# Head tiles of 512 columns by half the rows, with products 512 wide

## The edit

A head tile now holds 512 columns by 512 rows (half of the contraction) instead of 256 columns by 1024 rows. The two tiles together hold the same weights. One bank of 512 columns now belongs to a token tile instead of a column half, and each product is 512 columns wide. Behind a norm, the work goes by quarters: a quarter is one token tile, one head tile (`q`) and one half of it (two channel tiles, six products). The transposes of `q` = 1 stand behind the first quarter of `q` = 0, and those of the second token tile's `q` = 0 behind all of the first token tile. A semaphore (`rows_read`) frees the first head tile's slot. ScalarE's copies out of the banks, the transposes of the feed-forward heads and the layout in memory follow; ScalarE's and VectorE's lists around the norm are as before.

```diff
--- before
+++ after
@@ -207,7 +207,7 @@
     "tiles": {"D": [0, 4], "I": [2, 6, 3, 7], "S": [1, 5], "T": [2, 6], "V": [3], "X": [7], "O": [7, 6]},
     "out": {"S": [0, 1, 2, 6, 7], "T": [0, 1, 2, 6, 7], "V": [3], "X": [0, 1, 2, 6, 7], "O": [0, 1, 2, 6, 7]},
     "out1": {"S": [0, 1, 2], "T": [0, 1, 2], "V": [3], "X": [0, 1, 2], "O": [0, 1, 2]},
-    "norm": {"N": [0, 1, 2, 3]},
+    "norm": {"N": [0, 1, 2, 3], "Y": [0, 1], "W": [2, 3]},
 }
 
 
@@ -251,9 +251,11 @@
 
 def behind_norm(n, heads, closing):
 
-    first, second = [[((n, "xT", tt, q), "N") for q in range(2)] for tt in range(NT)]
-    tiles = [(key, "N") for key in heads]
-    return first + (second + tiles if closing else tiles + second)
+    turned = [((n, "xT", tt, q), "Y") for tt in range(NT) for q in range(2)]
+    tiles = [(key, "W") for key in heads]
+    if closing:
+        return [turned[0], turned[1], tiles[0], turned[2], turned[3], tiles[1]]
+    return [turned[0], tiles[0], turned[1], turned[2], tiles[1], turned[3]]
 
 
 def tail(l, kind):
...
@@ -535,10 +538,14 @@
                     eng.wait_ge(acc_full, (2 * l + (kind == "down") + 1) * PIECES)
                 else:
                     eng.wait_ge(rows_used, l * (3 + FT // 2 - 1) + number + 1 + 3 * (kind == "down"))
-            elif kind == "up":
-                wait_full(eng, (l, "up" if number >= HEAD else "head", number))
+            elif kind == "up" and number < HEAD or name in HEAD_TILES[l]:
+                n = 2 * l + (kind == "up")
+                if number == 0:
+                    eng.wait_ge(rows_read, n + 1)
+                else:
+                    wait_full(eng, (l, "head", 1) if kind == "up" else key)
             else:
-                wait_full(eng, key)
+                wait_full(eng, (l, "up", number) if kind == "up" else key)
 
         def half_tile(i):
             return slice(i * (TILE // 2), (i + 1) * (TILE // 2))
...
@@ -799,21 +806,24 @@
                                   (a_hi[:, k, :], a_lo[:, k, :]), k == 0, k == KT - 1)
                 return mm
 
-            def tokens(b, key, tt, norm=None):
+            def tokens(b, key, tt):
 
                 w = [part.rearrange("p (k c) -> p k c", k=KT) for part in weights(key)]
                 t = slice(tt * P, (tt + 1) * P)
-                tiles = [((a_hi[:, k, t], a_lo[:, k, t]), [part[:, k, :] for part in w]) for k in range(KT)]
-                out = b[:, tt * S:(tt + 1) * S]
-                if norm is None:
-                    for k in range(KT):
-                        mm = products(out, *tiles[k], k == 0, k == KT - 1)
-                    return mm
-                for q in range(2):
-                    turned = (norm, "xT", tt, q)
-                    wait_high(turned)
-                    mm = high_first(out, tiles[4 * q:4 * q + 4], lambda: wait_drained(pe, turned), q == 0, q == 1)
+                for k in range(KT):
+                    mm = products(b[:, tt * S:(tt + 1) * S], (a_hi[:, k, t], a_lo[:, k, t]),
+                                  [part[:, k, :] for part in w], k == 0, k == KT - 1)
                 return mm
+
+            def quarter(b, key, tt, q, h, ready):
+
+                i = tile_no[key]
+                pe.wait_ge(w_lo_done, 2 * i + h + 1)
+                high, low = [part[:, i % PARTS, :].rearrange("p (k c) -> p k c", k=KT // 2) for part in (w_hi, w_lo)]
+                t = slice(tt * P, (tt + 1) * P)
+                tiles = [((a_hi[:, 4 * q + k, t], a_lo[:, 4 * q + k, t]), (high[:, k, :], low[:, k, :]))
+                         for k in (2 * h, 2 * h + 1)]
+                return high_first(b, tiles, ready, (q, h) == (0, 0), (q, h) == (1, 1))
 
             def first_tiles():
 
@@ -822,34 +832,43 @@
                 banks = [open_bank((0, name)) for name in HEAD_TILES[0]]
                 pe.wait_ge(zeroed, 1)
                 for n in range(WARM):
-                    pe.matmul(banks[0][:, 0:512], s_hg[:, 0:P], s_hg[:, 0:512], start=True, stop=n < WARM - 1)
-                for i, rows in ((0, (0, 1)), (1, (0,)), (1, (1,))):
-                    high, low = [part[:, i, :].rearrange("p (k c) -> p k c", k=KT) for part in (w_hi, w_lo)]
+                    pe.matmul(banks[0], s_hg[:, 0:P], s_hg[:, 0:512], start=True, stop=True)
+                for q in range(2):
+                    high, low = [part[:, q, :].rearrange("p (k c) -> p k c", k=KT // 2) for part in (w_hi, w_lo)]
                     for h in range(2):
-                        pe.wait_ge(w_hi_done, 2 * i + h + 1)
-                        places = [(k, slice(tt * P, (tt + 1) * P), banks[i][:, tt * S:(tt + 1) * S])
-                                  for k in range(4 * h, 4 * h + 4) for tt in rows]
-                        for n, (k, t, out) in enumerate(places):
-                            if i == 0 and n % 4 == 0:
-                                pe.wait_ge(a_lo_done, k // 2 + 1)
-                            pe.matmul(out, a_hi[:, k, t], high[:, k, :], start=i > 0 and k == 0, stop=False)
-                            pe.matmul(out, a_lo[:, k, t], high[:, k, :], start=False, stop=False)
-                        pe.wait_ge(w_lo_done, 2 * i + h + 1)
-                        for k, t, out in places:
-                            mm = pe.matmul(out, a_hi[:, k, t], low[:, k, :], start=False,
-                                           stop=(k, t.start) == (KT - 1, rows[-1] * P))
-                    if rows[-1] == NT - 1:
-                        close_bank(mm)
+                        n = 2 * q + h + 1
+                        pe.wait_ge(w_hi_done, n)
+                        pe.wait_ge(a_lo_done, n)
+                        places = [(k, 4 * q + k, slice(tt * P, (tt + 1) * P), banks[tt])
+                                  for tt in range(NT) for k in (2 * h, 2 * h + 1)]
+                        for k, c, t, b in places:
+                            pe.matmul(b, a_hi[:, c, t], high[:, k, :], start=c == 0, stop=False)
+                            pe.matmul(b, a_lo[:, c, t], high[:, k, :], start=False, stop=False)
+                        pe.wait_ge(w_lo_done, n)
+                        for k, c, t, b in places:
+                            mm = pe.matmul(b, a_hi[:, c, t], low[:, k, :], start=False, stop=c == KT - 1)
+                            if c == KT - 1:
+                                close_bank(mm)
+                    if q == 0:
+                        mm.then_inc(rows_read, 1)
 
             def behind_norm_tiles(n, keys, heads):
 
-                banks = []
-                for key, head in zip(keys, heads):
-                    banks.append(open_bank(head))
-                    tokens(banks[-1], key, 0, norm=n)
-                x_transposes(n, 1)
-                for key, b in zip(keys, banks):
-                    close_bank(tokens(b, key, 1, norm=n))
+
+                for tt in range(NT):
+                    b = open_bank(heads[tt])
+                    for q, key in enumerate(keys):
+                        turned = (n, "xT", tt, q)
+                        wait_high(turned)
+                        quarter(b, key, tt, q, 0, lambda: wait_drained(pe, turned))
+                        if q == 0:
+                            x_transposes(n, tt, 1)
+                        mm = quarter(b, key, tt, q, 1, lambda: None)
+                        if (tt, q) == (1, 0):
+                            mm.then_inc(rows_read, 1)
+                    close_bank(mm)
+                    if tt == 0:
+                        x_transposes(n, 1, 0)
 
             def few_channels(key, w, n):
 
...
@@ -1099,7 +1117,7 @@
 
                 for r, tt, hf in rest(l):
                     add_output(l, r, tt, hf)
-                x_transposes(norm_after(l)[0], 0)
+                x_transposes(norm_after(l)[0], 0, 0)
 
             def add_tail(l, lefts, norm):
 
@@ -1107,23 +1125,23 @@
                 for tt in range(NT):
                     for i, (key, left) in enumerate(zip(keys, lefts)):
                         if tt == 1 and i == TAIL - 1 and norm not in (4, 8):
-                            x_transposes(norm, 0)
+                            x_transposes(norm, 0, 0)
                         for hf in range(2):
                             add_rows(key, left, tt, hf, False, i == TAIL - 1,
                                      hidden_ready(l, FT // 2 - TAIL + i) if tt == hf == 0 else None)
                 if norm == 4:
-                    x_transposes(norm, 0)
+                    x_transposes(norm, 0, 0)
 
             def turn_heads(l):
 
                 for j in range(HEAD):
                     b = open_bank((l, "up", j))
-                    wait_drained(pe, (l, "head", j))
                     for c in range(2):
                         for tt in range(NT):
-                            src = tt * S + c * P
+                            wait_drained(pe, (l, "head", tt))
+                            src = j * S + c * P
                             mm = pe.transpose(b[:, c * S + tt * P:c * S + (tt + 1) * P],
```

(33 more changed lines are left out.)

## The program it belongs to

```python
# first block, two layers; second block, two layers
x = layer_norm(ALPHA * x + mixer(x @ w_in) @ w_out, ...)      # LayerNorm behind each part
x = layer_norm(ALPHA * x + (silu(x @ w_gate) * (x @ w_up)) @ w_down, ...)
...
h = rmsnorm(x, attn_norm[layer])                              # RMSNorm ahead of each part
x = x + mixed(h @ w_in) @ w_o[layer]
h = rmsnorm(x, ffn_norm[layer])
x = x + conv_ffn(h, w_up[layer], conv_w[layer], conv_b[layer], w_down[layer])
...
return rmsnorm(x, final_norm)
```

## Where the time went without the edit

| what | before |
|---|---|
| time, median of 3 runs | 1415.01 us |
| the profiled execution's own time, and its span | 1413.5 us, 1411.7 us |
| granted TensorE clock, mean | 0.991 |
| TensorE (PE) busy | 1362.0 us (96%) |
| weight load (PEld) busy | 1251.1 us (89%) |
| VectorE (DVE) busy | 960.8 us (68%) |
| ScalarE (ACT) busy | 729.4 us (52%) |
| TensorE's waits ahead of the transposes (L885) for VectorE's `x` / for ScalarE's `res` | 8.6 us / 5.8 us |
| chain that ended last, by engine | PE 82%, DVE 10%, ACT 5%, issue 2% |

### Its profile

The page is one execution under the profiler, slowest core; times in us unless marked ns, Lnnn a source line. Parts: engine busy times, 40 slices in busy tenths (PEclk is TensorE's granted clock), DMA queues, the critical chain, the costliest instruction groups (busy, mean ns, idle before and its releaser), DMA issues.

```text
span 1411.7 us, 24782 instructions
## 1 busy us (share of the span) xinstructions
PE 1362.0 (96%) x10120; PEld 1251.1 (89%) x10120; DVE 960.8 (68%) x1624; ACT 729.4 (52%) x1216; POOL 97.0 (7%) x79
## 2 busy tenths in 40 slices
PE   9998899999999988999998999999999999999998
PEld 8997699999899868999988998889998998889997
DVE  5766775555859577655575785688778555687776
ACT  5855443334486644433345555554556555654554
POOL 0330000000005100000000011011110000000000
PEclk9999999999999999999999999999999999999999
DMA  8851255555443314655544434535554533545451
GB/s 320 295 184 62 90 179 180 181 185 187 153 193 122 121 60 148 233 183 179 180 150 138 153 115 147 179 142 191 193 193 167 194 115 126 194 170 188 180 179 60
DMA packets 38632, 233.24 MB, mean 165 GB/s; under 512 B 5016, under 2 KB 8808, under 8 KB 12152
## 3 DMA queue, kind: packets, MB, share of 16 engines
q1 hardware_dynamic: 36456, 224.18, 45.5%
q0 software_dynamic: 2064, 7.47, 1.6%
HBM read 230.55 MB, written 1.09 MB: 164 GB/s over the span
## 4 chain that ended last, share of the span: by engine, by line
PE 82%; DVE 10%; ACT 5%; issue 2%; POOL 0%; DVEq 0%; ACTq 0%; POOLq 0%
PE bank L776 20%; PE bank L777 19%; PE bank L778 19%; PE bank L784 4%; PE bank L785 4%; PE bank L788 4%; DVE w_lo L603 3%; PE bank L910 1%; DVE arena L1770 1%; ACT w_hi L593 1%; PE bank L1000 1%; PE bank L1035 1%; PE bank L1022 1%; PE bank L885 1%; PE bank L927 1%
## 5 line engine op out<-in xcount | busy, mean ns | idle before, releaser
L603 DVE TENSOR_TENSOR w_lo<-raw,w_hi 128x1024 fp32r<-128x1024 f32 x404 | 489.3, 1249 | 99.0 <-ACT w_hi L593 94.0
L776 PE MATMUL bank<-a_hi,w_hi 128*128 128x256 f32 x1856 | 530.1, 286 | 5.2 <-DVE w_lo L603 5.2
L777 PE MATMUL bank<-a_lo,w_hi 128*128 128x256 f32 x1856 | 526.0, 283 | 0.0
L778 PE MATMUL bank<-a_hi,w_lo 128*128 128x256 f32 x1856 | 525.9, 283 | 0.0
L593 ACT ACTIVATE w_hi<-raw 128x1024 fp32r<-128x1024 f32 x404 | 406.1, 1050 | 90.1 <-PE bank L778 62.0
L776 PEld LDWEIGHTS bank<-a_hi,w_hi 128*128 128x128 f32 x1856 | 356.7, 192 | 10.7 <-issue 7.7
L777 PEld LDWEIGHTS bank<-a_lo,w_hi 128*128 128x128 f32 x1856 | 356.7, 192 | 1.2
L778 PEld LDWEIGHTS bank<-a_hi,w_lo 128*128 128x128 f32 x1856 | 356.7, 192 | 0.0
L1770 DVE SCALAR_TENSOR_TENSOR arena<-bank,conv_col,arena 128x254 f32<-128x254 f32 (+1 forms) x176 | 76.6, 476 | 46.4 <-ACT arena L1328 44.8
L784 PE MATMUL bank<-w_hi,a_hi 128*128 128x256 f32 (+1 forms) x320 | 99.4, 332 | 6.5 <-ACT a_hi L619 3.4
L777 PE MATMUL bank<-w_lo,h_hi 128*128 128x512 f32 x264 | 105.3, 399 | 0.0
(11 more groups left out here) (274 smaller groups left out, 1895.7 us busy)
## 6 DMA issues: line engine op xcount, KB each, us to landing
raw<-in_stream SPq DMA_DIRECT2D x201, 1024.0 KB, 4.9
bias_t<-bias_rows SPq DMA_DIRECT2D x6, 512.0 KB, 6.9
heads_buf<-in_w SPq DMA_DIRECT2D x2, 1024.0 KB, 8.7
gains<-in_w SPq DMA_DIRECT2D x2, 1024.0 KB, 10.7
gains<-in_ln_g POOLq DMA_DIRECT2D x4, 512.0 KB, 3.9
gains<-in_ln_b POOLq DMA_DIRECT2D x4, 512.0 KB, 5.6
gains<-in_rms_g POOLq DMA_DIRECT2D x3, 512.0 KB, 4.0
res<-in_xT SPq DMA_DIRECT2D x4, 256.0 KB, 4.8
```

The lines of the kernel that those rows point to most:

```text
L603: dve.tensor_tensor(w_lo[:, i % PARTS, half_tile(h)], raw[:, i % SLOTS, half_tile(h)], w_hi[:, i % PARTS, half_tile(h)].bitcast(F32), ALU. ...
L776: pe.matmul(out, lh, rh, start=first, stop=False)
L777: pe.matmul(out, lh, rl, start=False, stop=False)
L778: return pe.matmul(out, ll, rh, start=False, stop=last)
```

## A guess before measuring

TensorE was taken to bound the kernel (96% busy), except behind every norm, where it waits for VectorE. Losses of 13 us in seven stages, less 0.6 at the start, gave +12 us: 1426 us, range 1419 to 1432.

## Measured

Slower: a run takes 1.6% more time than it did.

The changed kernel took 1438.97 us (median of 4 runs, 1435.6 to 1439.82) against 1415.09 us before: ratio 1.0162, 95% interval 1.015 to 1.0175. It is slower by 24 us. The profiled execution took 1439.06 us, its span is 1437.2 us.

What follows compares the result with a forecast made beforehand.

Steps and rivals of the forecast that it cites:

- The direction: Whole kernel: slower by over 0.2% given 83%, within 0.2% given 8%, faster by over 0.2% given 9%.
- The slide of the norm chain: Seven stages behind norms: later transposes delay a_lo and the second token tile's norm, losses of 1.0 to 2.8 us, 13 us together.
- the second token tile's products at full clock: Head products behind the norm wait: 512-wide products priced at 0.228 us each, with no slower clock considered.
- less what later starts and wider products give back: Seven stages: an unsized deduction from slides such as 1.3 and 2.7 us, leaving losses of 13 us.
- The gain of the width: Head products: 512-wide ones save 0.6 us a stage, at most 0.3 us real, as half falls before a wait.
- the 0.6 us at the start: Kernel start: wider products save 0.6 us, taken off the 13 us of losses.
- The rival: Norm chain in the stages has misread slack and the width counts in full: 1410.5 us; faster by over 0.2% given 9%.

## Afterwards

### Why the prediction missed by half

**The main cause.** The change put the transposes of the second half of a token tile (`q` = 1) behind a quarter of head products. VectorE and ScalarE work their lists in order, and both take that half's output ahead of the second token tile's norm, on which TensorE waits. So the norm starts later in each of seven stages (13.8 us in sum), and behind the wait TensorE runs a part of its products at half clock in six of them (12.4 us more behind the waits). With nothing but the first token tile's four transposes per stage put back, the kernel fell from 1439.0 to 1417.3 us; with both token tiles' put back to 1412.0 us.

**The direction, right.** The forecast was 1426 us (1419 to 1432), slower by the later norm chain. It is slower, at 1439.0 us, and the kernel before with only the first token tile's transposes split took 1431.3 us.

**The slide of the norm chain, right in its sum.** The prediction followed the transposes, `a_hi` and `a_lo` to the second tile's residual and got about 13 us of loss over seven stages. The stretch from the first token tile's transposes to the second tile's grew by 13.8 us. For the stage at 1090 us the prediction spoke of 2.7 us (2.6 by its own two times, 1092.0 and 1094.6); the stretch grew by 2.5. In the first stage `a_lo` was said to start near 179.3 us, that is 4.1 us behind the first transposes; it started 4.08 us behind. VectorE idled 2.10 us there with the next residual's input ready, for TensorE's products into its bank had ended by 174.7 us and the residual started only at 180.25. The Trainium skill says so of the queues: "ACT/DVE are strict FIFO" (TensorE: Matmul & The Clock Gate, section Architectural detail). The trace agrees, with those 2.10 us of idle time.

**The step that failed: the second token tile's products at full clock.** The sum took 512-wide products at 0.228 us each, "less what later starts and wider products give back". In the changed kernel they started 0.43 us apart at first, at a granted clock of 1.2 GHz, in six of the seven stages, and the part of the stages behind the wait took 64.9 us in sum, in the kernel before 52.4. With the waits filled by products that are thrown away, the clock in that part stayed at 2.4 GHz, it took 51.7 us, and the kernel 1428.3 us, near the forecast of 1426, which knew of no clock; the seven stages took 13.0 us more there than in the kernel before, just the loss forecast for them. So 13.2 us of TensorE's time (64.9 - 51.7) hang on the clock, and 10.6 us of the kernel's. The Trainium skill has the rule: "the default state is throttled, and activity releases the throttle" (TensorE: Matmul & The Clock Gate, section Part 1), and its section HAM oscillation describes groups of matmuls that each start slow behind a wait. The run with the waits filled agrees: full clock behind the wait in all seven stages, where six had lost it.

**What lost the clock.** Not the later norm alone. On the kernel before, splitting the first token tile's transposes alone made the second tile's come just as late (the stretches ahead of them took 83.7 us in sum, in the changed kernel 82.9), and only one more stage lost its clock behind them, beside the one that had lost it already. There most of TensorE's added idle time falls earlier in the stretch: right ahead of the second tile's transposes it idled 9.3 us in sum, in the changed kernel 17.0. In the changed kernel, putting the second token tile's transposes together left that idle time at 17.2 us and still saved 9.3 us behind it (64.9 to 55.6): at most 3.2 us (7 times 0.45) is the four transposes themselves, the rest is clock. So both the long wait and the split behind it seem to have a part in it; how the loss divides between them, and whether the wider products or the quarters moved the idle time, is not shown. The split leaves a second wait of 0.73 us behind the long one, with only four transposes between. Together, the transposes leave 0.30 us behind eight of them in the two stages that were at a clock of 0.81 and came back to full clock. That it is this second wait which tips the clock is argued from these numbers; no run changed it by itself, and in the first stage the kernel before had a second wait of 0.82 us at full clock, behind a first one of only 0.41.

**The gain of the width, right in size and small.** At most 0.3 us a stage was said to be real. With the wide products kept and all transposes put back, the products behind the wait took 6.92 us in one stage at full clock, in the kernel before 7.23, and the kernel took 1412.0 against 1415.2 us. Whether the 0.6 us at the start came cannot be read from single executions: the first transposes began at 175.57 us against 175.24, but over all profiled executions they began between 173.67 and 175.57 us with the new start and between 174.88 and 176.39 with the old one.

**The rival, wrong.** That the norm chain has slack and the width counts in full (1410.5 us) is close only to the kernel whose order was put back (1412.0 us); with the order of the change the chain had no slack, and the slide of 1.33 us in the first stage arrived whole.

### What to carry to other kernels

Before moving a step on one engine, look for what other engines' lists hold right behind its output: an in-order engine that is otherwise free will wait for it, and whatever stands next in its list slides too. Where a wait of TensorE grows, price the work behind it at half clock as well; here that nearly doubled the loss (24 us, with the waits filled 13). A change that bundles a gain (wider products, -3 us) with a new order (+27 us on top of it) is worth taking apart: the gain alone was real.

### What was not expected of the hardware

The clock fell behind rather short waits, and not behind each. Two stages of the changed kernel have the same wait of 1.44 us ahead of the second tile's transposes and 0.73 us behind them. In one the clock was granted in full, in the other not:

```profile
920.96 0.63 PE L902 MATMUL bank<-ident,res 128*128 128x128 f32 x4 [1.44 <-ACT res L1296]
922.32 0.64 PE L791 MATMUL bank<-w_hi,a_hi 128*128 128x512 f32 x1 [0.73 <-issue]
...
1119.95 0.63 PE L902 MATMUL bank<-ident,res 128*128 128x128 f32 x4 [1.44 <-ACT res L1296]
1121.31 0.47 PE L791 MATMUL bank<-w_hi,a_hi 128*128 128x512 f32 x1 [0.73 <-issue]
```

The first product behind it took 0.64 us in one and 0.47 us in the other, and the part behind the wait 8.98 and 7.40 us. The stage that kept its clock had the last down tile's products between the first transposes and the head products, so TensorE had been busy for longer. But waits and work ahead of them don't settle it either. With the first token tile's transposes put back, two stages had the same waits (0.30, 1.26 and 0.73 us) and the same 18.44 us of work at full clock in the 20 us ahead of the second tile's transposes. From there the first took 8.98 us at a granted clock of 0.81, the second 7.36 us at 1.00. What tells them apart stays open. And 10.6 us were won by adding 91 products: they lay in waits, and they kept the clock up for what followed.
